# Feed-forward of a decoder trunk: the reciprocal root moves from the down products to the inner tiles

## The chip, the cores and the metric

One core of a Trainium2 chip runs the whole inference step as one program. The metric is the device time of an execution in microseconds (us); lower is better. Before the change the median of three runs is 1988.03 us (1987.69 to 1989.12).

## The reference

The step is a two-layer trunk with width 1024 over 520 tokens (512 of a prompt and 8 samples). Each layer has a feed-forward block, a mixer (convolution in layer 0, differential attention in layer 1) and a second feed-forward block. What the change touches is the feed-forward, of which there are four:

```python
def rms_norm(x, g):
    y = xf * lax.rsqrt(jnp.mean(xf * xf, axis=-1, keepdims=True) + EPS)
    return (y * g)

def swiglu_ffn(x, w_in, w_out):
    gate, up = jnp.split(x @ w_in, 2, axis=-1)
    return (jax.nn.silu(gate) * up) @ w_out

x = x + 0.5 * swiglu_ffn(rms_norm(x, norm_ffn[l, 0]), ffn_w_in[l, 0], ffn_w_out[l, 0])
```

The inner width of `swiglu_ffn` is 2816, that is 22 tiles of 128. The reciprocal root `rsqrt(mean + EPS)` is one number per token. It can be multiplied in behind the first product, since it is the same for all channels of a token: into the gate before its silu, and into the up half anywhere behind its product.

## The kernel before, in words

Activations lie transposed: channels on the 128 partitions, the 520 tokens along the free dimension. Every fp32 operand is split into a high part (rounded) and a low part (the rest), and a product of two is three matmuls (high x high, low x high, high x low). The weights are split on the fly: a block of 128x1024 arrives by DMA, ScalarE rounds it to `w_hi` (line 1021), VectorE subtracts to get `w_lo` (line 1448, `split_lo`), two blocks ahead of TensorE; `w_lo` and `w_hi` are rings of three.

A feed-forward `f` (0 to 3) goes in three parts of 6, 8 and 8 inner tiles. Each part is an **up phase** followed by a **down phase**, and all run in that order. A residual buffer `x` takes the result of each down phase.

In an up phase (lines 1577 to 1672 on VectorE, 664 to 686 on TensorE) a group makes two gate tiles and two up tiles with a seven-product scheme: seven blocks ("items") of 24 matmuls each, whose partial sums VectorE adds up between PSUM and SBUF (line 1586; the names `gate_first`, `thirds`, `up_second`, `up_first`, `gate_second`). There are 3 groups in part 0 and 4 in parts 1 and 2. A group ends with a chain across two engines: VectorE `gate` multiplies the gate tiles by `rstd` (line 1611), ScalarE takes the silu (line 1133), VectorE `hidden` multiplies by the up tiles (line 1619, into `t_out`), ScalarE rounds to the high part (line 1139, `hidden_hi`), VectorE subtracts for the low part (line 1624, `hidden_lo`). The chain of a group runs within the next group, in pieces between the weight splits, in the order that the code writes by hand: `split`, `gate_second`, `gate`, `split`, `hidden`, `split`, `gate_first`, `hidden_lo`, `split` and so on. For the last group of a phase the chain is done in two halves of 260 tokens, the second one behind everything else; VectorE's program is in order, as is ScalarE's.

In a down phase TensorE (lines 629 to 662) makes 8 output tiles ("chunks"), each from the 6 or 8 inner tiles of the part, into two PSUM slots in turn. Its first two chunks are interleaved, in `down_ramp`:

```python
early, late = range(ph.tiles - 2), range(ph.tiles - 2, ph.tiles)
for tiles in (early, late):
    for c in range(2):
        chunk(ph, c, tiles=tiles)
```

so the two inner tiles of the last group are wanted only behind the `early` part of both chunks, which is 48 matmuls in part 0 and 72 in parts 1 and 2. VectorE `residual` (line 1694) splits the weights of a later chunk, waits for the chunk, multiplies it by `rstd` from PSUM into `t_gate` (line 1519), and adds half of that to `x` (line 1711). A part's first up phase follows the last down phase of the part before. The last tile of the program is done in halves (`last_half`, lines 1674 to 1692): from line 1681 on it ends in the final norm.

PSUM slots are handed back by `drained`, and ScalarE's `copy_p1` (line 1120) waits until `t_gate` is free of the residual work (`x_made`).

Of the kernel before, what the change touches and what calls it, by code (L numbers as in the profile page):

```python
# [16 lines left out]
P = 128  # L17
D = 1024
KD = D // P
# [17 lines left out]
PARTS = (6, 8, 8)  # L37
# [100 lines left out]
def trunk(nc, xT, vec_d, cst_d, rope_d, lam_d, stateT, state, cache_k, cache_v, pages, w_in, w_out, c_in, c_out,  # L138
# [8 lines left out]
    with ExitStack() as ctx:  # L147
# [4 lines left out]
        def sem(name):  # L152
            return ctx.enter_context(nc.semaphore(name))
# [18 lines left out]
        x = place("x", [P, KD, T])  # L172
# [117 lines left out]
        raw_full = [sem(f"raw_full{s}") for s in range(12)]  # L290
        s1_added, s2_added, s3_added, s4_added = ([sem(f"s{k}_added{i}") for i in range(2)] for k in range(1, 5))
        p1_copied, taken, gate_made, h_made = sem("p1_copied"), sem("taken"), sem("gate_made"), sem("h_made")
        x_copied, x_summed, x_made = sem("x_copied"), sem("x_summed"), sem("x_made")
        in_past = sem("in_past")
        hi_made = sem("hi_made")
        weights_ready = sem("weights_ready")
# [158 lines left out]
        def at(tensor, m):  # L455
            return tensor[:, m, :]
# [546 lines left out]
        def _(act):  # L1003
# [115 lines left out]
            def up(ph):  # L1119
                def copy_p1(g):  # L1120
                    act.wait_ge(chunk_used, ph.chunk0 + ITEMS * g + 1)
                    act.wait_ge(gate_made, 2 * (ph.group0 + g))
                    if g == 0 and ph.part:
                        act.wait_ge(x_made, KD * (len(PARTS) * ph.f + ph.part))
                    elif g == 0 and ph.f == 2:
                        act.wait_ge(v_turned, KD)
                        act.wait_ge(vs_copied, KD)
                    b = bank_of(g, 0)
                    nc.scalar.activation(t_gate[:, :, HALF:T], ps_all[:, b:b + 2, 0:HALF], ACT.Copy).then_inc(p1_copied, 1)

                def silu(g, cols=slice(0, T), made=2):
                    act.wait_ge(gate_made, 2 * (ph.group0 + g) + (1 if cols.start == 0 and made == 1 else 2))
                    nc.scalar.activation(t_act[:, :, cols], t_act[:, :, cols], ACT.Silu).then_inc(act_done, made)

                def hidden_hi(g, cols=slice(0, T), made=2):
                    act.wait_ge(h_made, 2 * (ph.group0 + g) + (1 if cols.start == 0 and made == 1 else 2))
                    if ph.f == 2 and ph.part == 0 and g == 0:
                        act.wait_ge(kv_out, N_KV_OUT)
                    nc.scalar.activation(rooms[ph.f].h_hi[:, 2 * g:2 * g + 2, cols], t_out[:, :, cols], ACT.Copy
                                         ).then_inc(h_hi_made, made)  # L1140

                first, second, last = slice(0, HALF), slice(HALF, T), ph.groups - 1
                for g in range(ph.groups):
                    for i in range(ITEMS):
                        if g or i or ph.part or ph.f != 2:
                            step(ph.chunk0 + ITEMS * g + i)
                        if ph is phases[0] and g == 0:
                            first_work(i)
                        if g and i == 1:
                            silu(g - 1)  # L1150
                        elif g and i == 2:
                            hidden_hi(g - 1)
                        elif not g and i == 5 and fresh(ph):
                            root(ps_stat_up)
                        elif g == last and i == 4:
                            silu(g, first, 1)
                        elif g == last and i == 6:
                            hidden_hi(g, first, 1)
                        if i == 1:
                            copy_p1(g)  # L1160
                silu(last, second, 1)
                hidden_hi(last, second, 1)
# [12 lines left out]
            def residual(ph):  # L1175
                if not ph.final:
                    for c in range(ph.chunks):
                        step(ph.chunk0 + c)
                    return
                key = (ph.kind, ph.f)  # L1180
                sums, s = SUMS_BEFORE[key], SET_AFTER[key]

                if ph is last_phase:
                    load_log_exp()

                for m in range(KD):
                    final = m == KD - 1
                    if final and ph is last_phase:
                        act.wait_ge(summed, sums + m - 1)
                        last_root()  # L1190
                        continue
                    if m == 0:
                        step(ph.chunk0)
                    if ph.kind == "down":
                        act.wait_ge(x_made, KD * (len(PARTS) * ph.f + ph.part) + m + 1)
                    else:
                        act.wait_ge(drained, ph.unit0 + m + 1)

                    def square():
                        act.wait_ge(summed, sums + m - 1)  # L1200
                        nc.scalar.activation(sq[:, m % 2, :], at(x, m), ACT.Square).then_inc(squared, 1)

                    def following():
                        if m < KD - 1:
                            step(ph.chunk0 + m + 1)

                    if s in (2, 6):
                        if m == 0 and s == 2:
                            act.wait_ge(out_done, 16 * 2)
                        if m % 2 == 0:  # L1210
                            square()
                            following()
                            pair_hi(s, m)
                        else:
                            copy_x(s, m)
                            following()
                            pair_combos(s, m)
                            square()
                    else:
                        if s is not None:  # L1220
                            nc.scalar.activation(at(xg_hi, m), at(x, m), ACT.Copy, scale=gain(s, m)).then_inc(xg_hi_made, 1)
                        square()
                        following()
# [205 lines left out]
        def _(dve):  # L1429
# [147 lines left out]
            def up(ph):  # L1577
# [37 lines left out]
                def hidden(g, cols=slice(0, T), made=2):  # L1615
                    dve.wait_ge(act_done, ph.pair0 + 2 * g + (1 if cols.start == 0 and made == 1 else 2))
                    dve.wait_ge(h_hi_made, ph.h0 + 2 * g)
                    dve.wait_ge(taken, sums_of(ph, g, 5))
                    nc.vector.scalar_tensor_tensor(t_out[:, :, cols], room.up[:, :, cols], -1.0, t_act[:, :, cols], ALU.mult, ALU.mult
                                                   ).then_inc(h_made, made)  # L1620

                def hidden_lo(g, cols=slice(0, T), made=2):
                    dve.wait_ge(h_hi_made, ph.h0 + 2 * g + (1 if cols.start == 0 and made == 1 else 2))
# [50 lines left out]
            def last_half(ph, half):  # L1674

                cols = slice(half * HALF, (half + 1) * HALF)
                if half:
                    dve.wait_ge(chunk_used, ph.chunk0 + ph.chunks)
                else:
                    dve.wait_ge(half_used, 1)  # L1680
                link(nc.vector.tensor_tensor(t_gate[:, 1, cols], unit[1][:, half, :], rstd[:, cols], ALU.mult))
                nc.vector.scalar_tensor_tensor(x[:, KD - 1, cols], t_gate[:, 1, cols], 0.5, x[:, KD - 1, cols], ALU.mult, ALU.add
                                               ).then_inc(half_added, 1)
                dve.wait_ge(half_rooted, half + 1)
                r, a = rstd[:, cols], acc[:, cols]
                link(nc.vector.scalar_tensor_tensor(a, ps_stat[:, half, :], EPS, r, ALU.add, ALU.mult))
                link(nc.vector.scalar_tensor_tensor(a, a, -0.5, r, ALU.mult, ALU.mult))
                nc.vector.scalar_tensor_tensor(r, a, 1.5, r, ALU.add, ALU.mult).then_inc(half_rstd, 1)
                dve.wait_ge(half_rstd, half + 1)
                for m in range(KD):  # L1690
                    nc.vector.scalar_tensor_tensor(x[:, m, cols], x[:, m, cols], col("final", m), r, ALU.mult, ALU.mult  # L1691
                                                   ).then_inc(final_done[half], 1)

            def residual(ph):
# [3 lines left out]
                for m in range(KD):  # L1698
# [5 lines left out]
                    if m == 0 or not ph.final:  # L1704
                        step(n)
                    dve.wait_ge(chunk_used, n + 1)
                    xm, tm = at(x, m), t_gate[:, m % 2, :]
                    if ph.kind == "down":
                        scaled(tm, m % 2).then_inc(drained, 1)
                        dve.wait_ge(drained, ph.unit0 + m + 1)  # L1710
                        nc.vector.scalar_tensor_tensor(xm, tm, 0.5, xm, ALU.mult, ALU.add).then_inc(x_made, 1)
                    elif ph.kind == "conv_out":
                        nc.vector.scalar_tensor_tensor(halves(xm), unit[m % 2], col("b_out", m), halves(xm), ALU.add, ALU.add
                                                       ).then_inc(drained, 1)
# [568 lines left out]
```

## Time and profile before

| | us |
|---|---|
| median of three runs | 1988.03 (1987.69 to 1989.12) |
| the profiled execution | 1987.28 |
| its span | 1985.4 |
| TensorE busy in it | 1914.5 (96%) |
| VectorE busy in it | 1431.8 (72%) |
| ScalarE busy in it | 873.8 (44%) |
| mean granted TensorE clock | 0.99 of full speed |

The profiled execution is 1.88 us longer than its span, which leaves out what lies around the first and last instruction. It is 0.75 us shorter than the median of the runs. In the rows below PE is TensorE, DVE is VectorE, ACT is ScalarE; a line such as L1624 is a line of the kernel. A timeline row has the start in us from the span's beginning, the duration in us, the engine, the line, the operation, the output tile and the inputs, the shape, and in brackets the idle time ahead of it and what ended that. An instruction can begin before the end of the one ahead of it as the rows give it.

### The profile page before, as it was taken

The numbers are of one execution on the slowest core, as the hardware profiler recorded it, in microseconds if no ns is written. First come the engines' busy times: TensorE is split into PE (matmuls) and PEld (weight loads), VectorE is DVE, ScalarE is ACT, GpSimd is POOL, SyncE is SP. The second block draws the span as 40 slices with busy tenths as digits, with TensorE's granted clock in tenths as the row PEclk, the third lists the DMA queues.
The fourth block names the chain that finished last, engine by engine and source line by source line (L and its number), as shares of the span: only waits on it lengthen the run. The fifth ranks groups of instructions, "written<-read, shape, count | busy, mean of one in ns | idle before, by whom it ended". The sixth has DMA issues, their size and how long they took to land. (4 is left out here: it accounts for less than half of the span.)

```text
span 1985.4 us, 36455 instructions
## 1 busy us (share of the span) xinstructions
PE 1914.5 (96%) x15236; PEld 1837.4 (93%) x15236; DVE 1431.8 (72%) x1775; ACT 873.8 (44%) x1259; POOL 336.9 (17%) x343
## 2 busy tenths in 40 slices
PE   4999999999899999999999999999998999999997
PEld 4999999988599999999999999999975799999997
DVE  6868667699878677586557767587678578685775
ACT  5525244455465344253245344244356554352442
POOL 1011010133221010111421010111422130110101
PEclk9999999999999999999999999999999999999998
DMA  9587684388557695864568695874677185967851
GB/s 277 138 238 171 197 217 118 89 168 172 106 149 183 168 216 145 213 149 128 153 173 218 162 241 125 219 175 121 189 226 256 45 208 115 247 150 215 200 120 62
DMA packets 318784, 340.71 MB, mean 172 GB/s; under 512 B 12163, under 2 KB 279812, under 8 KB 318476
## 3 DMA queue, kind: packets, MB, share of 16 engines
q1 hardware_dynamic: 275460, 216.97, 34.8%
q0 software_dynamic: 33840, 111.21, 30.0%
q10 hardware_dynamic: 9320, 10.20, 1.7%
q8 instruction: 121, 1.98, 0.4%
q14 instruction: 43, 0.35, 0.1%
HBM read 221.58 MB, written 7.53 MB: 115 GB/s over the span
## 5 line engine op out<-in xcount | busy, mean ns | idle before, releaser
L686 PE MATMUL ps_all<-xs_hi_low,w_hi 128*128 128x260 f32 x1848 | 526.2, 285 | 27.6 <-DVE w_lo L1448 19.4
L686 PE MATMUL ps_all<-xs_hi_low,w_lo 128*128 128x260 f32 x1848 | 525.3, 284 | 0.0
L686 PE MATMUL ps_all<-xs_lo_low,w_hi 128*128 128x260 f32 x1848 | 522.6, 283 | 0.0
L1021 ACT ACTIVATE w_hi<-raw 128x1024 fp32r<-128x1024 f32 (+1 forms) x255 | 262.5, 1029 | 375.1 <-PE ps_all L686 125.3
L1448 DVE TENSOR_TENSOR w_lo<-raw,w_hi 128x1024 fp32r<-128x1024 f32 (+1 forms) x255 | 314.6, 1234 | 114.5 <-ACT w_hi L1021 111.6
L686 PEld LDWEIGHTS ps_all<-xs_hi_low,w_hi 128*128 128x128 f32 x1848 | 350.4, 190 | 29.1 <-issue 17.9
L686 PEld LDWEIGHTS ps_all<-xs_lo_low,w_hi 128*128 128x128 f32 x1848 | 350.0, 189 | 0.1
L686 PEld LDWEIGHTS ps_all<-xs_hi_low,w_lo 128*128 128x128 f32 x1848 | 349.6, 189 | 0.0
L1021 ACT ACTIVATE w_hi<-raw_more_low 128x1024 fp32r<-128x1024 f32 x156 | 165.1, 1059 | 266.2 <-PE ps_all L686 163.3
L1448 DVE TENSOR_TENSOR w_lo<-raw_more_low,w_hi 128x1024 fp32r<-128x1024 f32 x156 | 192.8, 1237 | 97.7 <-ACT w_hi L1021 96.4
L656 PE MATMUL ps_all<-hs_hi_low,w_hi 128*128 128x260 f32 x1056 | 215.2, 284 | 0.7 <-DVE t_gate L1519 0.4
L656 PE MATMUL ps_all<-hs_hi_low,w_lo 128*128 128x260 f32 x1056 | 213.7, 282 | 0.0
L656 PE MATMUL ps_all<-hs_lo_low,w_hi 128*128 128x260 f32 x1056 | 213.5, 282 | 0.0
L1519 DVE TENSOR_TENSOR t_gate<-ps_all,rstd 128x520 f32<-128x520 f32 x119 | 82.7, 695 | 134.2 <-PE ps_all L656 130.8
L686 PE MATMUL ps_all<-xs_hi_high,w_hi 128*128 128x260 f32 x616 | 174.7, 284 | 3.2 <-DVE t_gate L1586 1.4
L686 PE MATMUL ps_all<-xs_hi_high,w_lo 128*128 128x260 f32 x616 | 174.5, 283 | 0.0
L686 PE MATMUL ps_all<-xs_lo_high,w_hi 128*128 128x260 f32 x616 | 173.5, 282 | 0.0
L656 PEld LDWEIGHTS ps_all<-hs_hi_low,w_hi 128*128 128x128 f32 x1056 | 163.1, 188 | 1.8 <-DVE w_lo L1448 1.0
L656 PEld LDWEIGHTS ps_all<-hs_lo_low,w_hi 128*128 128x128 f32 x1056 | 163.5, 188 | 0.0
L656 PEld LDWEIGHTS ps_all<-hs_hi_low,w_lo 128*128 128x128 f32 x1056 | 163.2, 188 | 0.0
L2076 POOL DMA_DIRECT2D raw_more_low<-raw_more_low x72 | 64.3, 966 | 530.6 <-DMA raw_more_low<-w_in 242.4
L656 PE MATMUL ps_all<-xg_hi,w_hi 128*128 128x260 f32 x640 | 131.6, 287 | 0.3 <-DVE w_lo L1448 0.3
(255 smaller groups left out, 3584.7 us busy)
## 6 DMA issues: line engine op xcount, KB each, us to landing
raw_more_low<-w_in SPq DMA_DIRECT2D x105, 512.0 KB, 7.4
raw<-w_in SPq DMA_DIRECT2D x82, 512.0 KB, 6.7
raw_more_low<-raw_more_low POOLq DMA_DIRECT2D x72, 512.0 KB, 6.7
raw<-w_out SPq DMA_DIRECT2D x64, 512.0 KB, 4.1
raw<-raw POOLq DMA_DIRECT2D x60, 512.0 KB, 7.1
raw_more_high<-w_in SPq DMA_DIRECT2D x30, 512.0 KB, 7.2
raw<-w_out SPq DMA_DIRECT2D x32, 384.0 KB, 3.5
made<-made POOLq DMA_DIRECT2D x41, 256.0 KB, 5.7
```

Source lines behind the costliest of these rows:

```text
L656: mm = nc.tensor.matmul(unit[slot][:, s, :], w[:, ring, k * P:(k + 1) * P], m[:, s * HALF:(s + 1) * HALF], start=k == 0 and i == 0, stop=k ...
L686: mm = nc.tensor.matmul(ps_all[:, bank, 0:HALF], w[:, ring, j * GW + q * P:j * GW + (q + 1) * P], m, start=j == 0 and k == 0, stop=j == PA ...
L1021: nc.scalar.activation(w_hi[:, n % RING, 0:width], src, ACT.Copy).then_inc(hi_made, 1)
L1448: nc.vector.tensor_tensor(w_lo[:, n % RING, 0:width], src, w_hi[:, n % RING, 0:width], ALU.subtract).then_inc(weights_ready, 1)
L1519: return nc.vector.tensor_tensor(halves(out), unit[slot], halves(rstd[:, :]), ALU.mult)
L2076: pool.dma_start(block_of(ph, g, to), block_of(ph, g, of), accum_op=ALU.add).then_inc(done[in_second(ph, g)], 16)
```

## The change

The down phases no longer multiply by `rstd`; instead the product of silu(gate) and up is multiplied by `rstd` in `t_out`, in a second VectorE instruction of the same size behind `hidden`, with a wait of VectorE on itself between the two. A down chunk is then one VectorE instruction, `x += 0.5 * PSUM`, in place of two with a wait between them. `x_made` goes; what waited for it waits for `drained`, and `copy_p1` waits only for what stood in `t_gate` behind the v phase.

```diff
                 def copy_p1(g):
                     act.wait_ge(chunk_used, ph.chunk0 + ITEMS * g + 1)
                     act.wait_ge(gate_made, 2 * (ph.group0 + g))
-                    if g == 0 and ph.part:
-                        act.wait_ge(x_made, KD * (len(PARTS) * ph.f + ph.part))
-                    elif g == 0 and ph.f == 2:
+                    if g == 0 and ph.f == 2 and ph.part == 0:
                         act.wait_ge(v_turned, KD)
...
-                    if ph.kind == "down":
-                        act.wait_ge(x_made, KD * (len(PARTS) * ph.f + ph.part) + m + 1)
-                    else:
-                        act.wait_ge(drained, ph.unit0 + m + 1)
+                    act.wait_ge(drained, ph.unit0 + m + 1)
...
                     nc.vector.scalar_tensor_tensor(t_out[:, :, cols], room.up[:, :, cols], -1.0, t_act[:, :, cols], ALU.mult, ALU.mult
-                                                   ).then_inc(h_made, made)
+                                                   ).then_inc(product_made, made)
+                    dve.wait_ge(product_made, 2 * (ph.group0 + g) + (1 if cols.start == 0 and made == 1 else 2))
+                    nc.vector.tensor_tensor(t_out[:, :, cols], t_out[:, :, cols],
+                                            rstd[:, cols].unsqueeze(1).broadcast_to([P, 2, cols.stop - cols.start]), ALU.mult
+                                            ).then_inc(h_made, made)
...
-                link(nc.vector.tensor_tensor(t_gate[:, 1, cols], unit[1][:, half, :], rstd[:, cols], ALU.mult))
-                nc.vector.scalar_tensor_tensor(x[:, KD - 1, cols], t_gate[:, 1, cols], 0.5, x[:, KD - 1, cols], ALU.mult, ALU.add
+                nc.vector.scalar_tensor_tensor(x[:, KD - 1, cols], unit[1][:, half, :], 0.5, x[:, KD - 1, cols], ALU.mult, ALU.add
                                                ).then_inc(half_added, 1)
...
                     if ph.kind == "down":
-                        scaled(tm, m % 2).then_inc(drained, 1)
-                        dve.wait_ge(drained, ph.unit0 + m + 1)
-                        nc.vector.scalar_tensor_tensor(xm, tm, 0.5, xm, ALU.mult, ALU.add).then_inc(x_made, 1)
+                        nc.vector.scalar_tensor_tensor(halves(xm), unit[m % 2], 0.5, halves(xm), ALU.mult, ALU.add
+                                                       ).then_inc(drained, 1)
```

## Rows read from the trace of the kernel before

**Rows 1.** The page, busy time and share of the span, by engine.
```profile
PE 1914.5 (96%) x15236; PEld 1837.4 (93%) x15236; DVE 1431.8 (72%) x1775; ACT 873.8 (44%) x1259; POOL 336.9 (17%) x343
```

**Rows 2.** The waits of TensorE: us in total, times, longest.
```profile
PE ps_all L686 <- DVE w_lo L1448: 19.9, 5, 14.9
...
PE ps_all L656 <- DVE t_gate L1519: 0.4, 1, 0.4
```

**Rows 3.** Busy time by stretch: an up phase of four groups (f 1, part 1).
```profile
694.40:775.30 80.90, 80.84 (x675) 80.63 (x673) 60.35 (x64) 37.72 (x39) 11.19 (x13) 1.00 0.76 178
```

**Rows 4.** Groups of VectorE's instructions by shape: busy us, mean ns.
```profile
L1519 DVE TENSOR_TENSOR t_gate<-ps_all,rstd 128x520 f32<-128x520 f32 x119 | 82.7, 695 | 134.2 <-PE ps_all L656 130.8 <-POOL k_new L2152 3.0
...
L1611 DVE TENSOR_TENSOR t_act<-t_gate,rstd 128x520 f32<-128x520 f32 x24 | 16.7, 696 | 0.4
...
L1512 DVE SCALAR_TENSOR_TENSOR acc<-ps_all,rstd 128x520 f32<-128x520 f32 x7 | 4.9, 699 | 15.7 <-ACT rstd L1079 15.7
```

**Rows 5.** VectorE's timeline at the last chunk of a down phase.
```profile
694.57 0.70 DVE L1519 TENSOR_TENSOR t_gate<-ps_all,rstd 128x520 f32<-128x520 f32 x1 [1.76 <-PE ps_all L656]
695.30 0.70 DVE L1711 SCALAR_TENSOR_TENSOR x<-t_gate,x 128x520 f32<-128x520 f32 x1
695.92 1.22 DVE L1448 TENSOR_TENSOR w_lo<-raw_more_low,w_hi 128x1024 fp32r<-128x1024 f32 x1
```

**Rows 6.** VectorE's timeline, last `hidden_lo` of two up phases (f 1 part 2, f 2 part 1).
```profile
909.98 0.70 DVE L1624 TENSOR_TENSOR hs_lo_low<-t_out,hs_hi_low 128x520 fp32r<-128x520 f32 x1 [0.70 <-ACT hs_hi_low L1139]
...
1236.14 0.70 DVE L1624 TENSOR_TENSOR hs_lo_high<-t_out,hs_hi_high 128x520 fp32r<-128x520 f32 x1 [0.70 <-ACT hs_hi_high L1139]
```

**Rows 7.** TensorE's timeline, first late matmul behind each of those two.
```profile
910.96 0.40 PE L656 MATMUL ps_all<-hs_hi_low,w_hi 128*128 128x260 f32 x2
...
1236.99 0.48 PE L656 MATMUL ps_all<-hs_hi_high,w_hi 128*128 128x260 f32 x2
```

**Rows 8.** VectorE's timeline at the end of part 0, f 1 and f 3.
```profile
663.66 0.70 DVE L1624 TENSOR_TENSOR hs_lo_low<-t_out,hs_hi_low 128x520 fp32r<-128x520 f32 x1 [0.70 <-ACT hs_hi_low L1139]
...
1673.52 1.22 DVE L1448 TENSOR_TENSOR w_lo<-raw_more_low,w_hi 128x1024 fp32r<-128x1024 f32 x1
...
1684.52 0.70 DVE L1624 TENSOR_TENSOR hs_lo_low<-t_out,hs_hi_low 128x520 fp32r<-128x520 f32 x1 [0.71 <-ACT hs_hi_low L1139]
```

**Rows 9.** TensorE's timeline, first late matmul of part 0 in f 1, 2, 3.
```profile
665.50 0.41 PE L656 MATMUL ps_all<-hs_hi_low,w_hi 128*128 128x260 f32 x2
...
1118.34 0.47 PE L656 MATMUL ps_all<-hs_hi_high,w_hi 128*128 128x260 f32 x2 [0.51 <-DVE hs_lo_high L1624]
...
1686.01 0.40 PE L656 MATMUL ps_all<-hs_hi_low,w_hi 128*128 128x260 f32 x2
```

**Rows 10.** VectorE's timeline inside up phases of part 0, f 2 and f 3.
```profile
1078.54 1.24 DVE L1619 SCALAR_TENSOR_TENSOR t_out<-up_sum_high,t_act 128x1040 f32<-128x1040 f32 x1 [1.22 <-ACT t_act L1133]
...
1081.06 0.69 DVE L1586 TENSOR_TENSOR t_gate<-t_gate,ps_all 128x520 f32<-128x520 f32 x1
...
1667.62 1.24 DVE L1619 SCALAR_TENSOR_TENSOR t_out<-up_sum_low,t_act 128x1040 f32<-128x1040 f32 x1
...
1670.01 0.69 DVE L1586 TENSOR_TENSOR t_gate<-t_gate,ps_all 128x520 f32<-128x520 f32 x1
```

**Rows 11.** TensorE's timeline: two waits, at the start and in f 2.
```profile
41.67 0.56 PE L686 MATMUL ps_all<-xs_hi_low,w_hi 128*128 128x260 f32 x1 [2.87 <-issue]
...
1081.89 0.36 PE L686 MATMUL ps_all<-xs_hi_high,w_hi 128*128 128x260 f32 x1 [1.40 <-DVE t_gate L1586]
```

**Rows 12.** Busy time by stretch behind those two waits; 1.00 or 0.50 is the clock.
```profile
41.70:44.40 2.70, 2.70 (x12) 2.70 (x13) 0.90 (x1) 2.00 (x2) 0.00 (x0) 0.50 1.17 288
...
1081.90:1085.00 3.10, 3.10 (x26) 3.10 (x27) 3.10 (x3) 0.93 (x1) 0.00 (x0) 1.00 0.95 188
```

**Rows 13.** VectorE's timeline, second half of the last tile.
```profile
1974.40 0.42 DVE L1681 TENSOR_TENSOR t_gate<-ps_all,rstd 128x260 f32<-128x260 f32 x1
1974.86 0.43 DVE L1682 SCALAR_TENSOR_TENSOR x<-t_gate,x 128x260 f32<-128x260 f32 x1
```

More of the change, by code:

```diff
@@ L292, in trunk @@
         p1_copied, taken, gate_made, h_made = sem("p1_copied"), sem("taken"), sem("gate_made"), sem("h_made")
-        x_copied, x_summed, x_made = sem("x_copied"), sem("x_summed"), sem("x_made")
+        x_copied, x_summed = sem("x_copied"), sem("x_summed")
+        product_made = sem("product_made")
         in_past = sem("in_past")
@@ L1706, in residual @@
                     dve.wait_ge(chunk_used, n + 1)
-                    xm, tm = at(x, m), t_gate[:, m % 2, :]
+                    xm = at(x, m)
                     if ph.kind == "down":
-                        scaled(tm, m % 2).then_inc(drained, 1)
-                        dve.wait_ge(drained, ph.unit0 + m + 1)
-                        nc.vector.scalar_tensor_tensor(xm, tm, 0.5, xm, ALU.mult, ALU.add).then_inc(x_made, 1)
+                        nc.vector.scalar_tensor_tensor(halves(xm), unit[m % 2], 0.5, halves(xm), ALU.mult, ALU.add
+                                                       ).then_inc(drained, 1)
                     elif ph.kind == "conv_out":
```

## Prediction

> **What bounds the kernel now.** I read the page first: TensorE is busy 96% of the span, VectorE 72% [rows 1]. So a VectorE instruction counts only where TensorE waits for it. Next come the waits of TensorE: the largest, 19.9 us for split weights, has 14.9 us in one piece, at the program's start, and the down phases' wait for VectorE to empty a PSUM slot is 0.4 us in all [rows 2]. The instructions that the change removes therefore hold up almost nothing today. Third, busy time by stretch: in an up phase of four groups TensorE works all of its 80.9 us and VectorE 60.35 of them [rows 3]. There VectorE has idle time on average, but it works a fixed order, so what decides is how late each of its results is against the matmul that wants it. That I read in the two timelines side by side, at the places where the added instruction stands ahead of something that TensorE wants soon. Divided out, a matmul takes 80.84 / 675 = 0.120 us [rows 3].
>
> **Removed, in the down phases.** 12 phases of 8 chunks lose one VectorE instruction each: line 1519 (0.695 us) and line 1711 (0.70 us) become one instruction that reads PSUM and an SBUF operand [rows 4, 5]. Line 1512 has that form and takes 0.699 us [rows 4], so I price the fused one at 0.70. Some 96 x 0.70 = 67 us of VectorE's time go. It is worth nothing to TensorE but the 0.4 us above, since a chunk's slot is wanted only after another chunk of 36 or 48 matmuls (4.3 or 5.8 us). If that cover were gone, the saving would be 0.73 us a chunk. `x_made` on ScalarE changes nothing by itself: the waits move to `drained`, which now comes with the same instruction. No DMA is added or moved; the down phases' loads follow the splits, which stay.
>
> The end of the program is the exception. There the last half tile is multiplied at 1974.40 and added at 1974.86, with nothing else running beside this pair [rows 13]: one goes, **-0.46 us**. The first half's pair gains nothing, because the matmul that follows has its other operand no sooner.
>
> **Added, in the up phases.** 44 groups get a multiply by `rstd`: 32 for a whole pair of tiles, 12 in two halves. The half form exists in line 1611: 0.696 us [rows 4]. It waits for the instruction in front of it. Such a pair starts 0.73 us apart, while one that doesn't wait starts 0.62 us behind its predecessor [rows 5]. So each inserted half pushes what is behind by 0.73 us. A bound from below is 0.62, with the wait free; from above 0.84, with its 0.11 paid on both sides. I take 0.73, the row of just this pattern.
> The Trainium skill, "VectorE: DVE Perf Modes", section "The DRAIN you can't avoid", says that copies with a semaphore after each took as long as copies with one after the last, so that the semaphore costs nothing. These rows disagree by 0.11 us; by the rule the sum below would be some 2.6 us less.
>
> **The up-to-down border, parts 1 and 2 (8 times).** The last group's chain ends with `hidden_lo` of its second half, and TensorE wants it behind the 72 early matmuls. I compare its end with the first late matmul. In f 2 part 1 it ends at 1236.14 + 0.70 = 1236.84 and the matmul starts at 1236.99, 0.15 later [rows 6, 7]. 0.15 is the bare handover: where TensorE is known to wait, it starts at 1118.34 behind an end that is as close [rows 9]. So no time is spare there. In f 1 part 2 the end is 910.68 and the start 910.96: 0.13 spare [rows 6, 7]. The eight lie between these two. Both halves' multiplies stand in the chain: the first half's, because VectorE works without a pause from the split of the first chunk to `gate_second`; the second half's directly. Push 2 x 0.73 = 1.46, less 0 to 0.13, some 1.40: 8 x 1.40 = **+11.2 us**.
>
> **The same border, part 0 (4 times).** Here only 48 matmuls cover, but the chain starts earlier. f 1: end 664.36, matmul 665.50, spare 1.14 - 0.15 = 0.99, cost 0.47. f 2: TensorE already waits 0.51 us: cost 1.46. f 3: end 1685.22, matmul 1686.01, spare 0.64 [rows 8, 9]. But in f 3 the split at 1673.52 has no idle time in front of it, so the last-but-one group's whole multiply (1.2 us, next part) is not made up for before the chain: 1.46 + 1.2 - 0.64 = 2.0. f 0 lies between f 1 and f 3; I take 1.0. Sum 0.47 + 1.46 + 2.0 + 1.0 = **+4.9 us**. Without the carried delay it would be 1.5 less.
>
> **Inside the up phases (32 whole multiplies).** A whole `hidden` takes 1.24 us [rows 10], so the inserted one pushes by 1.24 + 0.03 = 1.27 at most, less what the following split was waiting for ScalarE anyway; I take 1.0 to 1.2. Behind it stand a weight split, then `gate_first`, for which the fifth block of TensorE waits. f 2: `gate_first` ends at 1081.75 and TensorE, already waiting 1.40 us, starts at 1081.89 [rows 10, 11]: cost 1.0. f 3: it ends at 1670.70; the fifth block comes 120 matmuls (14.4 us) ahead of 1686.01, at 1671.6 [rows 9, 10], spare some 0.8, cost 0.4. Most other groups have more to spare. Sum **+1.4 us**, bounds 1.0 and 2.0.
> What else stands behind the multiply, ScalarE's rounding and the later splits, is late by the same, but blocks of 24 matmuls last 2.9 us and the splits are two ahead; the idle time in front of the split of the last block takes up the rest. POOL's additions of weight blocks wait for early splits, which are ahead of the multiply in the order.
>
> **Sum:** 11.2 + 4.9 + 1.4 - 0.5 = **+17.0 us** on the profiled execution's 1987.28, that is 2004.3; it stands 0.75 below the median of the runs, so I forecast **2005 us** (slower by 0.85%). The unknown prices move it by: the wait, 24 half multiplies x 0.11 = 2.6 both ways; the carried delay, 1.5 down; the inside, 0.4 down and 0.6 up.
>
> **Rivals.**
> *Not slower:* the border's cover holds. The chain's head would have to start 1.46 us earlier, by the VectorE time that the down phases give back. Against it: the spare is 0 to 0.13 at eight borders, and the head waits for a weight block, not for VectorE. It decides where the spare reaches 1.46. Then only the tail counts: 1988.0 - 0.5 = 1987.5. Chance 0.05.
> *Half hidden:* the first half's multiply fits in a pause that the rows don't show me. One push of 0.73 a border: 8 x 0.67 = 5.4, part 0 2.5, inside 1.4, tail -0.5: +8.8, 1997. Chance 0.08.
> *The order within the group binds more often:* the delay of `gate_first` reaches TensorE in about 10 groups at 0.4 us: +4 more, 2009. For it: f 3 has but 0.8 spare [rows 9, 10]. Chance 0.12.
> *The clock falls:* after a wait of 2.87 us TensorE ran at 0.50 of full speed, its 1.2 GHz level, for 2.7 us or more; after one of 1.40 us it stayed at 1.00 [rows 11, 12]. The new waits are 1.3 to 1.5 us (2.0 in f 3, 2.4 in f 2 with the old one). If each of 12 borders lost half of 2.7 us: +16, 2021. Chance 0.06.
> The Trainium skill, "TensorE: Matmul & The Clock Gate", Part 1, says that idling drops the array to the lower level and activity restores it; by that rule, with waits long enough, the time would be this rival's.
>
> **How the numbers follow.** The forecast has 0.67, something faster that I don't see 0.02. The range 1996 to 2011 holds the forecast with its bounds, the half-hidden and the group case; it leaves out "not slower", the clock and the unseen, 0.13, and the rest for bounds beyond mine. About 0.2% (4 us) is what a measurement can tell from no change. Slower: 0.67 + 0.08 + 0.12 + 0.06 = 0.93; same 0.05; faster 0.02.
>
> **What would show it.** Right: at the 12 borders TensorE waits 1.3 to 2 us for line `hidden_lo`, 16 us in all where 0.5 was; VectorE's busy time falls by some 10 us (67 less, 32 x 1.24 + 24 x 0.70 = 57 more), from 1431.8 to about 1422; the granted clock stays 1.00 behind the borders; the last half tile's chain is 0.46 shorter. Wrong: no such waits at the borders, or waits for split weights inside the up phases, or 0.50 behind a border.

## The result, and the profile after

The changed kernel takes **2010.05 us** (median of 4 runs, 2006.26 to 2012.71) beside 1988.57 us for the kernel before on the same chip: a ratio of **1.0109 [1.0095, 1.0123]**, or 21.5 us more. The forecast was 2005, with a range of 1996 to 2011. The profiled execution took 2012.37 us with a span of 2010.5, so it is 25.1 us longer than the profiled one of before.

Line numbers moved a little: the up matmuls are line 687, the down matmuls 657, the split of weights 1444, the up phases' additions 1582 (`gate_first` is one of them), silu's input 1607, `hidden` 1615, the new multiply 1618, `hidden_lo` 1624, the fused down instruction 1708, the last half tile 1681.

The page of the changed kernel, busy time by engine (against [rows 1]):

```profile
PE 1922.9 (96%) x15236; PEld 1841.9 (92%) x15236; DVE 1421.4 (71%) x1734; ACT 873.4 (43%) x1259; POOL 337.6 (17%) x343
```

VectorE lost 10.4 us of work, the forecast's balance of 67 us gone and 57 us come, and the kernel is slower. The waits of TensorE in the changed kernel (us in total, times, longest) say why; they answer to [rows 2]:

```profile
PE ps_all L687 <- DVE w_lo L1444: 20.0, 5, 15.0
PE ps_all L657 <- DVE hs_lo_low L1624: 9.8, 9, 1.3
...
PE ps_all L687 <- DVE t_gate L1582: 4.2, 3, 2.5
...
PE ps_all L657 <- DVE hs_lo_high L1624: 4.0, 3, 2.0
...
PE ps_all L657 <- DVE w_lo L1444: 0.8, 3, 0.3
PE ps_all L657 <- DVE x L1708: 0.4, 1, 0.4
```

All 12 borders between an up and a down phase now wait for `hidden_lo`, 9 and 3 times, 13.8 us in all, where one wait of 0.51 us stood [rows 9]. The three waits of an up matmul for `gate_first` (4.2 us) were one of 1.40 [rows 11]. The rest of the two lists differs by at most 1.4 us a line, and the 0.4 us that a down chunk waits for a PSUM slot is unchanged.

What the added and the changed instructions cost, from VectorE's groups by shape (busy us, mean ns; to be read with [rows 4]):

```profile
L1708 DVE SCALAR_TENSOR_TENSOR x<-ps_all,x 128x520 f32<-128x520 f32 x95 | 66.3, 698 | 159.8 <-PE ps_all L657 159.8
...
L1618 DVE TENSOR_TENSOR t_out<-t_out,rstd 128x1040 f32<-128x1040 f32 x32 | 39.8, 1243 | 3.3
...
L1618 DVE TENSOR_TENSOR t_out<-t_out,rstd 128x520 f32<-128x520 f32 x24 | 16.8, 700 | 0.8
```

0.698, 1.243 and 0.700 us, against 0.70, 1.24 and 0.696 in the forecast: the instructions cost what was said. VectorE's timeline in the changed kernel, at the border of f 2 part 1, shows where the time is lost (start, duration, then the idle time ahead and what ended it):

```profile
1241.80 1.23 DVE L1444 TENSOR_TENSOR w_lo<-raw,w_hi 128x1024 fp32r<-128x1024 f32 x1 [3.47 <-ACT w_hi L1022]
...
1245.32 0.70 DVE L1615 SCALAR_TENSOR_TENSOR t_out<-up_sum_high,t_act 128x520 f32<-128x520 f32 x1 [0.48 <-DVE up_sum_high L1582]
1246.06 0.70 DVE L1618 TENSOR_TENSOR t_out<-t_out,rstd 128x520 f32<-128x520 f32 x1
1246.68 1.22 DVE L1444 TENSOR_TENSOR w_lo<-raw,w_hi 128x1024 fp32r<-128x1024 f32 x1
...
1250.56 0.70 DVE L1615 SCALAR_TENSOR_TENSOR t_out<-up_sum_high,t_act 128x520 f32<-128x520 f32 x1 [0.71 <-ACT t_act L1132]
1251.29 0.70 DVE L1618 TENSOR_TENSOR t_out<-t_out,rstd 128x520 f32<-128x520 f32 x1
1252.70 0.70 DVE L1624 TENSOR_TENSOR hs_lo_high<-t_out,hs_hi_high 128x520 fp32r<-128x520 f32 x1 [0.71 <-ACT hs_hi_high L1138]
```

From the split at 1241.80, where VectorE had been idle for 3.47 us, to the last `hidden_lo` it takes 10.90 us. The same stretch took 9.42 before (1226.72 to 1236.14, the end of it in [rows 6]). Two multiplies of 0.73 are the difference of 1.48.

TensorE's timeline in the changed kernel, at places that the rest of the text refers to:

```profile
87.87 0.36 PE L687 MATMUL ps_all<-xs_hi_low,w_hi 128*128 128x260 f32 x1 [0.74 <-DVE t_gate L1582]
...
673.64 0.48 PE L657 MATMUL ps_all<-hs_hi_low,w_hi 128*128 128x260 f32 x2 [1.16 <-DVE hs_lo_low L1624]
...
1093.75 0.36 PE L687 MATMUL ps_all<-xs_hi_high,w_hi 128*128 128x260 f32 x1 [2.51 <-DVE t_gate L1582]
...
1131.92 0.47 PE L657 MATMUL ps_all<-hs_hi_high,w_hi 128*128 128x260 f32 x2 [2.00 <-DVE hs_lo_high L1624]
...
1247.95 0.51 PE L657 MATMUL ps_all<-hs_hi_high,w_hi 128*128 128x260 f32 x2 [0.30 <-DVE w_lo L1444]
1253.55 0.48 PE L657 MATMUL ps_all<-hs_hi_high,w_hi 128*128 128x260 f32 x2 [1.02 <-DVE hs_lo_high L1624]
...
1692.48 0.36 PE L687 MATMUL ps_all<-xs_hi_low,w_hi 128*128 128x260 f32 x1 [0.93 <-DVE t_gate L1582]
...
1708.47 0.47 PE L657 MATMUL ps_all<-hs_hi_low,w_hi 128*128 128x260 f32 x2 [1.35 <-DVE hs_lo_low L1624]
```

The border of f 2 part 1 waits twice: at 1247.95 for a split that the first half's multiply made late, and at 1253.55, 0.15 us behind the end of `hidden_lo`, for the rest. So a row of `hidden_lo` shows less than a border loses. Hence I take the loss of a border from the length of its down phase, from its first matmul to the first matmul of the next phase, changed kernel less before (of the last one, to its own last matmul):

| border of | part 0 | part 1 | part 2 |
|---|---|---|---|
| f 0 | +1.56 | +1.42 | +1.41 |
| f 1 | +1.41 | +1.40 | +1.42 |
| f 2 | +2.99 | +1.49 | +1.45 |
| f 3 | +1.59 | +1.41 | +1.27 |

### The profile page after: what moved, and what is told of

The parts are those of the page before. It is cut to its first block and busy times, and to the rows that moved or that the text cites. A ratio compares the mean times of both kernels' runs of the same rounds, so it can differ in the third digit from the quotient of the medians.

```text
span 2010.5 us, 36446 instructions
## 1 busy us (share of the span) xinstructions
PE 1922.9 (96%) x15236; PEld 1841.9 (92%) x15236; DVE 1421.4 (71%) x1734; ACT 873.4 (43%) x1259; POOL 337.6 (17%) x343
## 5 line engine op out<-in xcount | busy, mean ns | idle before, releaser
L1708 DVE SCALAR_TENSOR_TENSOR x<-ps_all,x 128x520 f32<-128x520 f32 x95 | 66.3, 698 | 159.8 <-PE ps_all L657 159.8
```

Source lines behind the costliest of these rows:

```text
L1708: nc.vector.scalar_tensor_tensor(halves(xm), unit[m % 2], 0.5, halves(xm), ALU.mult, ALU.add).then_inc(drained, 1)
```

## The experiments

Theory: both halves' multiplies stand in the chain to each border, and the whole ones are late at a few places of part 0. Rivals: the fused instruction costs something; only one half counts; the delay of `gate_first` is paid in many groups.

**The fused down instruction alone.** The multiply is taken out of the changed kernel.

```diff
-                                                   ).then_inc(product_made, made)
-                    dve.wait_ge(product_made, ...)
-                    nc.vector.tensor_tensor(t_out[:, :, cols], t_out[:, :, cols], ...)
+                                                   ).then_inc(h_made, made)
```

> Leaves out the multiplication of the inner tiles by the reciprocal root altogether and keeps the fused down instruction. Theory A (the whole cost is the inserted multiplies in VectorE's ordered work; the fusion gives only the 0.46 us at the end): 1987.5 to 1988.6 us, ratio to before 0.9994 to 1.0001, waits for hidden_lo at the borders back to about 0.5 us in all. Rival B (the fused instruction itself holds PSUM slots or x longer and carries the 4 to 5 us that the forecast missed): 1992 us or more.

Measured: 1987.22 us (12 runs, 1980.16 to 1989.44), ratio 0.9991 [0.998, 1.0001]. That is a little below what was expected. Its waits of TensorE have only the 0.5 us for `hidden_lo` that stood before, at one border, and `gate_first` is back at one wait:

```profile
PE ps_all L687 <- DVE w_lo L1444: 20.9, 5, 15.0
...
PE ps_all L687 <- DVE t_gate L1582: 1.4, 1, 1.4
...
PE ps_all L657 <- DVE hs_lo_high L1620: 0.5, 1, 0.5
```

VectorE is busy 1368.6 us in it, 63 us less than before [rows 1], and that buys 0.2% at most. The loss is not in the down phases.

**The multiply alone.** The kernel before, with only the new multiply and its wait, the two down instructions as they were (it multiplies by `rstd` twice).

```diff
-                                                   ).then_inc(h_made, made)
+                                                   ).then_inc(product_made, made)
+                    dve.wait_ge(product_made, 2 * (ph.group0 + g) + ...)
+                    nc.vector.tensor_tensor(t_out[:, :, cols], t_out[:, :, cols], ...
+                                            ).then_inc(h_made, made)
```

> The kernel before with the inserted multiply added, and the two instructions of the down phases kept (so the root is multiplied in twice). Theory A: 2008 to 2012 us, as the changed kernel plus 0.5. Rival B: 2005 us, some 4 to 5 less than the changed kernel.

Measured: 2011.99 us (2010.11 to 2012.63), ratio 1.0119 [1.01, 1.0138], the changed kernel's within the intervals. The borders lose 1.40 to 1.59 again, f 2 part 1 alone 1.12. The whole loss comes with the multiply, and what VectorE's time in the down phases gives back lies within the intervals.

**Whole multiplies alone**, and **half multiplies alone.** In the changed kernel, the 24 halves or the 32 whole ones are left out (a running count of `product_made` in place of the formula).

```diff
+                    if not (made == 2):
+                        return
```

In the kernel with the halves alone the test reads `made == 1`.

> The changed kernel without the 24 half multiplies of the last groups (their tiles stay without the root); the 32 whole ones stay. Theory A: the 8 borders of parts 1 and 2 lose their waits, what stays is the late gate_first in part 0 (2.2 us) and the delay carried to the borders of part 0 (up to 1 us each): 1990 to 1994 us. Rival C (the whole multiplies saturate VectorE and make the borders late): 2000 us or more.

> The changed kernel without the 32 whole multiplies; the 24 half ones at the borders stay. Theory A: 8 x 1.40 + 0.5 + 0.5 + 1.5 + 0.8 at the borders of part 0 - 0.5 = +14: 2002 to 2004 us, no waits for gate_first beyond those of before. Rival C: below 1996 us.

Measured: whole alone 1992.89 us (10 runs), ratio 1.0028 [1.0019, 1.0038]; halves alone 2001.16 us (4 runs), 1.0072 [1.0051, 1.0092], 0.8 us below what was expected. TensorE's timeline with the whole ones alone has no wait for `hidden_lo` but the one of before (0.53 us, f 2 part 0), and these three for `gate_first`:

```profile
88.03 0.36 PE L687 MATMUL ps_all<-xs_hi_low,w_hi 128*128 128x260 f32 x1 [0.83 <-DVE t_gate L1583]
...
1086.36 0.36 PE L687 MATMUL ps_all<-xs_hi_high,w_hi 128*128 128x260 f32 x1 [2.52 <-DVE t_gate L1583]
...
1674.92 0.36 PE L687 MATMUL ps_all<-xs_hi_low,w_hi 128*128 128x260 f32 x1 [1.20 <-DVE t_gate L1583]
```

With the halves alone, TensorE's timeline at two borders, f 1 part 0 and f 2 part 1:

```profile
668.12 0.48 PE L657 MATMUL ps_all<-hs_hi_low,w_hi 128*128 128x260 f32 x2 [0.31 <-DVE hs_lo_low L1628]
...
1245.84 0.48 PE L657 MATMUL ps_all<-hs_hi_high,w_hi 128*128 128x260 f32 x2 [1.00 <-DVE hs_lo_high L1628]
```

By the lengths of the phases six borders of parts 1 and 2 lose 1.40 to 1.44 with the halves alone; f 2 part 1 loses 1.12 and f 3 part 2 1.28, and these two phases are shorter by 0.31 and 0.22 in the kernel without the multiply too. In part 0, f 0, f 1 and f 3 lose 0.53 to 0.55 (1.41 to 1.59 in the changed kernel). With the whole ones alone no border loses more than 0.10. So a whole multiply costs next to nothing at a border by itself, and about 1.0 us there on top of the halves: the carried delay, at three borders.

**No whole multiply in part 0.** The 8 of part 0 are left out, the other 24 and all halves stay.

```diff
+                    if ph.part == 0 and made == 2:
+                        return
```

> The changed kernel without the 8 whole multiplies in the parts 0 (their tiles stay without the root). Theory A (in part 0 the whole multiply makes gate_first late and its delay is carried to the border): three borders of part 0 fall from 1.4 to 1.6 down to about 0.5, the gate_first waits of 0.7 to 1.1 go: 2003 to 2006 us. Rival E (each of the 32 whole multiplies costs the same): 2008 us or more.

Measured: 2002.83 us (1998.98 to 2004.37), ratio 1.0069 [1.0055, 1.0084], 0.4% less than the changed kernel and 0.2 us below what was expected. Part 0's borders lose 0.53, 0.54, 3.00 and 0.55, and the waits for `gate_first` are as before. If each of the 32 whole multiplies cost the same, the 24 of parts 1 and 2 would have kept the time at 2008 us or above. That rival falls.

**The second half's multiply moved into an idle time.** On `room.up` in place of `t_out`, between silu's input and `hidden`, where VectorE waits 0.70 us for ScalarE; the first half stays.

```diff
+                dve.wait_ge(taken, sums_of(ph, last, 5))
+                nc.vector.tensor_tensor(room.up[:, :, second], room.up[:, :, second],
+                                        rstd[:, second]..., ALU.mult).then_inc(product_made, 1)
+                dve.wait_ge(product_made, products_so_far[0])
                 hidden(last, second, 1)
```

> The changed kernel with only the 12 second halves moved: multiplied into the up tiles while VectorE waits for the silu. Theory A (both halves push the chain, 0.73 us each): the borders of parts 1 and 2 fall from 1.4 to 0.7, 2000 to 2003 us. Rival F (the first half is covered, all is in the second): borders near 0, 1994 us or less.

Measured: 2001.39 us (1998.02 to 2003.71), ratio 1.0063 [1.0048, 1.0078]. Six borders of parts 1 and 2 lose 0.72 to 0.77 where they lost 1.40 to 1.46; f 2 part 1 loses 0.47 (1.49 in the changed kernel) and f 3 part 2 0.59 (1.27). Its waits of TensorE:

```profile
PE ps_all L657 <- DVE hs_lo_low L1628: 3.7, 9, 0.7
...
PE ps_all L657 <- DVE hs_lo_high L1628: 2.0, 3, 1.3
```

Each half has its own share of some 0.7 us at the border; "half hidden" is excluded.

**Every multiply moved ahead of `hidden`.** The same 56 multiplies, but of the up tiles: a whole one behind `up_first`, the second half's in the wait for silu. In the last group `hidden` of the first half moves behind the following split, its `hidden_lo` to the end of the chain, and in some phases (`late`) one split behind `up_first`.

```diff
+                def scale_up(g, cols=slice(0, T), made=2):
+                    dve.wait_ge(taken, sums_of(ph, g, 5))
+                    nc.vector.tensor_tensor(room.up[:, :, cols], room.up[:, :, cols], ...
+                                            ).then_inc(product_made, made)
...
-                    step(n + 5)
+                    late = g == last and not in_second(ph, g)
+                    if not late:
+                        step(n + 5)
...
-                        hidden(g, first, 1)
+                        scale_up(g, first, 1)
+                    if late:
+                        step(n + 5)
...
-                        hidden_lo(g, first, 1)
+                        hidden(g, first, 1)
...
+                        scale_up(g)
...
+                scale_up(last, second, 1)
                 hidden(last, second, 1)
+                hidden_lo(last, first, 1)
```

> The changed kernel with the same number of multiplies, but on the up tiles as soon as they are complete, in VectorE's idle time: for whole pairs right behind up_first, in the last group the second half's within the wait for the silu; hidden_lo of the first half goes into the wait for the last rounding, and where the first chunk's weights come late their split goes behind up_first. Theory A (what counts is what stands in the ordered chain, not VectorE's busy time): no waits for hidden_lo or gate_first beyond before, 1985 to 1988 us. Rival D (the 57 us of multiplies cost by their amount): 2003 us or more.

Measured: 1983.5 us (12 runs, 1980.47 to 1988.66), ratio **0.9979 [0.997, 0.9989]**: it beats both kernels, the one before by 0.2%, and lies 1.5 us below what was expected. No wait for `hidden_lo` is left, and that for `gate_first` is one of 1.4 us. VectorE's timeline at the border of f 1 part 1:

```profile
779.20 0.70 DVE L1607 TENSOR_TENSOR t_act<-t_gate,rstd 128x520 f32<-128x520 f32 x1
779.82 0.69 DVE L1613 TENSOR_TENSOR up_sum_low<-up_sum_low,rstd 128x520 f32<-128x520 f32 x1
780.66 0.70 DVE L1622 SCALAR_TENSOR_TENSOR t_out<-up_sum_low,t_act 128x520 f32<-128x520 f32 x1 [0.15 <-DVE up_sum_low L1613]
781.28 1.49 DVE L1627 TENSOR_TENSOR hs_lo_low<-t_out,hs_hi_low 128x520 fp32r<-128x520 f32 x2
```

The multiply at 779.82 stands where VectorE otherwise waited 0.70 us for silu, and the first half's `hidden_lo` where it waited for the rounding. They push next to nothing: from silu's input (779.20) to `hidden` (780.66) it takes 1.46 us, and 1.40 at the same border before.

**That kernel's order, without a multiply or a fused instruction**, and **that kernel once more**, on another occasion. The order is the kernel before with the moves of the diff above and no `scale_up`.

> The kernel before, with its two down instructions and without any new multiply, but in the order of e5_scale_early (the late split behind up_first, hidden of the first half behind the second chunk's split, its hidden_lo into the last rounding's wait). Theory G (e5 gains on the kernel before by the order, at f 2 and at the last down phase, and by 0.46 us of the fusion): 1985 to 1987.5 us, about 0.5 to 1 more than e5 on this chip. Rival H (the gain comes from the fusion and the early scaling): 1988 to 1989 us.

> e5_scale_early once more beside it on the same chip. Theory G: 0.5 to 1 us below e9. Rival H: 3 to 5 us below it.

Measured: order alone 1985.08 us (12 runs), ratio 0.9985 [0.9976, 0.9994]; the moved multiplies again 1984.26 us (11 runs), 0.9983 [0.9974, 0.9992]. So the moved multiplies cost nothing that can be seen, and most of the gain is the order's; what the fused instruction adds to it lies within the intervals, and stays open.

**The changed kernel again**, for its spread and its clock.

> The changed kernel once more, for the size. Theory A with the carried delay: 2007 to 2012 us. Forecast without it: 2005 us.

Measured: 2009.71 us (2008.2 to 2011.94), ratio 1.0108 [1.0093, 1.0123]. Its clock fell at another place than in the first profile; the rows follow below.

## Why the prediction was right in its mechanism, and 5 us short

| step | forecast, us | profiles |
|---|---|---|
| 8 borders of parts 1 and 2 | +11.2 | +11.3 |
| 4 borders of part 0, without the clock | +4.9 | +6.0 |
| inside the up phases | +1.4 | +2.8 |
| the clock | 0 (a rival) | +1.5 |
| tail | -0.46 | -0.5 |
| sum | +17.0 | +21.1 |

The measured ratio is +21.5 us, with 18.9 to 24.5 as its interval. The profiled pair differs by 25.1. What the sum lacks of that lies mostly where the change does nothing, and it is the clock: a second stretch at the lower level at the program's start, which the kernel without the multiply has too and which costs both 1.7 us, and 1.7 us in the attention between f 2 and f 3 (last section). The stretch at the start, in the changed kernel (1.00 before):

```profile
47.40:51.00 3.60, 3.60 (x17) 3.42 (x16) 3.57 (x6) 1.34 (x3) 0.85 (x1) 0.53 0.59 184
```

**Right: the bound, and the eight borders.** Both halves' multiplies push, 0.73 each, and no spare time was there: 1.40 to 1.49 us at seven borders and 1.27 at the eighth. The kernels with the halves alone and with one half moved show it by two different edits.

**Right: removed work is worth next to nothing.** The fused instruction alone gives a ratio of 0.9991 [0.998, 1.0001], the tail included.

**Right: the tail.** One instruction is left where a pair stood [rows 13]; VectorE's timeline of the changed kernel:

```profile
1999.94 0.42 DVE L1681 SCALAR_TENSOR_TENSOR x<-ps_all,x 128x260 f32<-128x260 f32 x1
```

From the last down matmul to the end of the span the changed kernel is 0.45 us shorter, the kernel with the fused instruction alone 0.46; with the multiply alone, where the pair stays, nothing is gained.

**Mis-sized: the border of part 0, the carried delay.** Without it the step was right: the forecast says that the sum would be 1.5 less, 3.4; the kernel without whole multiplies in part 0 has 0.53 + 0.54 + 0.55 and, at f 2, 3.00 less 1.5 for the clock, 3.1. The failed step is "f 1 ... cost 0.47": the carried delay was counted in f 3, where the split had no idle time in front of it (2.0, some 0.4 too much), and in small part in f 0. It comes in f 0, f 1 and f 3 alike, about 1.0 us each (1.56, 1.41 and 1.59 against some 0.54). Two splits in f 1 part 0 show how: one ahead of the last whole `hidden`, one behind it. In the kernel before VectorE had no idle time ahead of the first and 0.97 us ahead of the second; the row above them is ScalarE's rounding that feeds the first, with its wait for the accumulating DMA:

```profile
643.07 1.06 ACT L1021 ACTIVATE w_hi<-raw_more_low 128x1024 fp32r<-128x1024 f32 x1 [2.17 <-DMA raw_more_low<-raw_more_low]
644.16 1.23 DVE L1448 TENSOR_TENSOR w_lo<-raw_more_low,w_hi 128x1024 fp32r<-128x1024 f32 x1
...
652.43 1.22 DVE L1448 TENSOR_TENSOR w_lo<-raw_more_low,w_hi 128x1024 fp32r<-128x1024 f32 x1 [0.97 <-ACT w_hi L1021]
```

In the changed kernel the rounding waits longer for the DMA, and the idle time stands ahead of the first split and not of the second:

```profile
650.94 1.06 ACT L1022 ACTIVATE w_hi<-raw_more_low 128x1024 fp32r<-128x1024 f32 x1 [3.24 <-DMA raw_more_low<-raw_more_low]
652.03 1.23 DVE L1444 TENSOR_TENSOR w_lo<-raw_more_low,w_hi 128x1024 fp32r<-128x1024 f32 x1 [1.12 <-ACT w_hi L1022]
...
660.31 1.22 DVE L1444 TENSOR_TENSOR w_lo<-raw_more_low,w_hi 128x1024 fp32r<-128x1024 f32 x1
```

The state of before at one place was read as the state after: a pause of 0.97 us ahead of the later split was taken for a buffer that the multiply couldn't use up. In the changed kernel VectorE first loses 1.1 us at the earlier split, then 1.1 us to the whole multiply; the pause covers one of the two. The longer wait for the DMA by itself carries nothing to the border: in the kernel without whole multiplies in part 0 it is as long in f 3, and that border loses 0.55.

```profile
1678.70 1.06 ACT L1022 ACTIVATE w_hi<-raw_more_low 128x1024 fp32r<-128x1024 f32 x1 [3.41 <-DMA raw_more_low<-raw_more_low]
...
1679.79 1.23 DVE L1445 TENSOR_TENSOR w_lo<-raw_more_low,w_hi 128x1024 fp32r<-128x1024 f32 x1 [1.29 <-ACT w_hi L1022]
```

That the whole multiply by itself, without the longer wait, would have fitted into the pause is argued from these rows; no run tried it. Why the wait is longer stays open: it is 3.2 us or more in f 0, f 1 and f 3 of every profile with whole multiplies in part 0 behind `hidden`, and 2.1 to 4.4 in the others.

**Mis-sized: inside the up phases.** The waits for `gate_first` grew by 1.11 in f 2 (2.51 less 1.40; forecast 1.0), by 0.93 in f 3 (forecast 0.4) and by 0.74 in f 0, which the forecast did not look at. In f 0 and f 3 the rounding ahead of it waits longer for the accumulating DMA too (4.38 and 4.57 us; 2.92 and 3.99 before). The kernel with the whole multiplies alone has the same three. "Most other groups have more to spare" holds for all but one or two: in the second execution of the changed kernel, where the rounding in f 1 waits 4.64 us for the accumulating DMA, a fourth place waits,

```profile
657.76 0.36 PE L687 MATMUL ps_all<-xs_hi_low,w_hi 128*128 128x260 f32 x1 [1.00 <-DVE t_gate L1582]
```

and with the multiply alone and with one half moved one in f 0 part 1 (0.41 us). The 2009 us of the rival "the order within the group binds more often" are near the result, but by its mechanism, some 10 groups, it is excluded: no profile has more than four such places.

**A rival that came in part: the clock.** The forecast kept it for every border, at 0.06, or not at all. Of what the change touches it came at one place. The stretches are those of busy time and clock in the changed kernel; an up phase of four groups (f 1 part 1, to [rows 3]), then behind the wait for `gate_first` in f 2, then behind that for `hidden_lo` in f 2:

```profile
702.60:783.50 80.90, 80.80 (x674) 80.59 (x672) 62.85 (x66) 36.87 (x38) 11.22 (x13) 1.00 0.74 175
...
1093.80:1097.00 3.20, 3.20 (x27) 3.20 (x28) 3.20 (x4) 1.14 (x3) 0.00 (x0) 1.00 0.52 102
...
1133.40:1136.20 2.80, 2.80 (x15) 2.80 (x15) 1.66 (x2) 0.84 (x1) 0.00 (x0) 0.50 0.48 140
```

About 3 us at 0.50, the 1.2 GHz level, lose 1.5 us: in the second execution, where the clock stays at 1.00 behind this border, it loses 1.48 us in place of 2.99, and the forecast has 1.46 there. The two stretches at the start and in the attention are not in this row.

## What to carry to other kernels

An instruction added to an engine that works a fixed order costs at each place where its push exceeds the spare of the result behind it, however idle the engine is on average; subtracting the two timelines at each such place gave eight of twelve borders to within 0.13 us. A spare next to an earlier added instruction must be worked out with that instruction already in place, at every repetition and not only at the one that has no pause today; here a longer wait for a DMA had used it up. And before work is moved for its count of instructions, look for the waits on another engine that the chain holds already: the same multiplies cost 1.09% behind `hidden` and nothing, with a better order, ahead of it, in part inside the wait for silu.

## What the runs showed of the hardware

**The clock after a short wait.** In the changed kernel it stayed at 1.00 behind waits of 1.0 to 1.35 us at the borders, and behind 2.51 us in f 2, and fell to 0.50 behind 2.00 us, 38 us later. In the second execution of the same kernel it fell behind the first of these two waits:

```profile
1093.80:1097.20 3.40, 3.40 (x18) 3.40 (x18) 3.40 (x4) 1.00 (x2) 0.00 (x0) 0.53 0.46 90
```

With the whole multiplies alone it didn't fall there, behind 2.52 us:

```profile
1086.40:1090.00 3.60, 3.60 (x30) 3.60 (x31) 3.60 (x4) 1.53 (x3) 0.00 (x0) 1.00 0.46 91
```

With the multiply alone and with one half moved it fell behind the wait of 2.51 us; with the halves alone and without whole multiplies in part 0, behind the one of 1.99. Where the longest wait in f 2 is 1.40 us, it didn't fall. So one of two waits of 2.0 to 2.5 us costs 1.5 us more in six of the seven profiles that have one, once in each; which of the two, and when neither does, is open. The Trainium skill, "TensorE: Matmul & The Clock Gate", Part 1, says that idling drops the array to the lower level: these traces agree where it fell, and show waits of 2.5 us behind which it did not.

**A wait of VectorE on itself.** `hidden` at 1250.56 and the multiply that waits for it at 1251.29 start 0.73 us apart; the multiply at 1246.06 and the split at 1246.68, which doesn't wait for it, 0.62. The 0.11 us came at all 24 halves: each multiply starts 0.73 or 0.74 us behind its `hidden`. The Trainium skill, "VectorE: DVE Perf Modes", section "The DRAIN you can't avoid", says that a semaphore between copies costs nothing; for an instruction that waits on the one before it, these rows disagree.

**An operand in PSUM.** The fused instruction with a PSUM operand took 698 ns, the multiply of the same shape with both in SBUF 700.

**A stage that varies by itself.** Between f 2 and f 3, in the attention, which no edit here touches, the twelve profiled executions took from 212.6 to 218.7 us, 215.7 before and 217.4 in the changed kernel. The length goes with the granted clock: 0.98 in the stage where it took 212.6 us, 0.97 before, 0.96 in the changed kernel, 0.95 where it took 218.7; one execution fits less well (216.2 at 0.98). Two profiles alone differ by that much; the ratios of many runs don't.
